# Sample queries on 32-row strips and a batched retention norm in a hybrid attention/retention step

## The diff under test

It does four things.

1. The sample queries times states are taken for two sequences at once. The 64 sample rows are cut into two halves of 32 rows (sequences 0 to 3 and 4 to 7); the sequences are taken in the order 0, 4, 1, 5, ... (`ORD`, also for loading and storing the states), and at each even b two sequences, one of each half, are multiplied into partitions 0 to 31 and 32 to 63 of bank 5, with 32-column query tiles. At odd b nothing of this is left.
2. The cross probabilities times values go the same way, with 32-column tiles on four strips of 32 partitions: two halves of the rows times even and odd heads. `cpz` gets its own place with room for all sequences and is zeroed before the keys; `vb_used` is gone; the last values have their own place; VectorE takes the result out instead of ScalarE.
3. The outputs O0 to O3 and OI are copied to `ON` by ScalarE. VectorE takes only mean and variance of each, out of `ON`.
4. The scale chain runs once per head for all five tiles (five columns), at the end of chunk C, with one square root; then five instructions scale `ON` in place.

```diff
+ORD = [b for g in range(DEC_B // 2) for b in (g, g + DEC_B // 2)]
+HB = NS // 2
@@ TensorE, cross @@
-                for b in range(DEC_B):
-                    pe.wait_ge(cpz_ready, DEC_B * l + b + 1)
-                    pe.wait_ge(v_in[b], 16 * (l + 1))
-                    for h in range(XH):
-                        for m in range(2):
-                            mm = pe.matmul(bk[0:NS, h * P:(h + 1) * P], cpz[:, b % 2, 4 * m + 2 * (h % 2) + h // 2],
-                                           Vb[b][:, m, h * P:(h + 1) * P], start=((b, h, m) == (0, 0, 0)), stop=((b, h, m) == last))
+                for b in range(DEC_B // 2):
+                    pe.wait_ge(cpz_ready, DEC_B // 2 * l + b + 1)
+                    for n in (b, b + DEC_B // 2):
+                        pe.wait_ge(v_in[n], 16 * (l + 1))
+                    for m in range(2):
+                        for pair in range(2):
+                            for odd in range(2):
+                                for g in range(2):
+                                    at, h = NS * odd + HB * g, 2 * pair + odd
+                                    mm = pe.matmul(bk[at:at + HB, pair * P:(pair + 1) * P], cpz[:, b, g, 4 * m + 2 * odd + pair],
+                                                   Vb[b + DEC_B // 2 * g][:, m, h * P:(h + 1) * P],
+                                                   start=((b, m, pair) == (0, 0, 0)), stop=((b, m, pair) == last))
@@ TensorE, retention_step @@
-                    if m == 0:
-                        pe.wait_ge(state_in[b % 4], 32 * h + (16 * (b // 4) + 16))
+                    if m == 0 and b % 2 == 0:
+                        for n in (b, b + 1):
+                            pe.wait_ge(state_in[n % 4], 32 * h + (16 * (n // 4) + 16))
+                            wait_apart()
                         for k in range(2):
-                            mm = pe.matmul(bank[5][0:NS, :], qz[:, k, b], Wst[:, b % 4, k], start=False, stop=(b == 7 and k == 1))
+                            for n in (b, b + 1):
+                                half = slice(HB * (ORD[n] // 4), HB * (ORD[n] // 4) + HB)
+                                mm = pe.matmul(bank[5][half, :], qz[:, k, ORD[n]], Wst[:, n % 4, k], start=False, stop=(b == 6 and k == 1))
@@ ScalarE, gates_step and c_evac @@
-                    act.wait_ge(var_ready, plan.st["gn"] + 1 + 5 * h + int(name[1]))
-                    act.activation(stat[:, 66:67], stat[:, 65:66], ACT.Sqrt).then_inc(std_ready, 1)
+                    act.wait_ge(*is_full(stage, name, i))
+                    copy(ON[:, int(name[1])], bank_of(stage, name)[:, :]).then_inc(FREE(stage, name), 1)
...
-                act.wait_ge(var_ready, plan.st["gn"] + 5 + 5 * h)
-                act.activation(stat[0:NS, 66:67], stat[0:NS, 65:66], ACT.Sqrt).then_inc(std_ready, 1)
+                act.wait_ge(*is_full(stage, "OI", i))
+                copy(ON[0:NS, NT], bank_of(stage, "OI")[0:NS, :]).then_inc(FREE(stage, "OI"), 1)
+                act.wait_ge(var_ready, plan.st["gn"] + 1 + h)
+                act.activation(stat[:, 101:106], stat[:, 96:101], ACT.Sqrt).then_inc(std_ready, 1)
@@ VectorE, cross @@
+                do(v.memset(cpz, 0.0))
                 for b in range(DEC_B):
                     v.wait_ge(*is_full(st, f"K{b}1"))
...
-                do(v.memset(cpz, 0.0))
-                for b in range(DEC_B):
-                    at = slice(b * DEC_T, (b + 1) * DEC_T)
-                    if b >= 2:
-                        v.wait_ge(vb_used, 7 * l + b - 1)
-                        v.memset(cpz[:, b % 2, :, at.start - 2 * DEC_T:at.stop - 2 * DEC_T], 0.0)
-                    v.tensor_copy(cpz[:, b % 2, :, at], pr[:, :, at]).then_inc(cpz_ready, 1)
+                for b in range(DEC_B // 2):
+                    for g in range(2):
+                        n = b + DEC_B // 2 * g
+                        ins = v.tensor_copy(cpz[:, b, g, :, b * DEC_T:(b + 1) * DEC_T], pr[:, :, n * DEC_T:(n + 1) * DEC_T])
+                    ins.then_inc(cpz_ready, 1)
...
+                v.wait_ge(*is_full(st, "OS"))
+                for odd in range(2):
+                    ins = v.tensor_copy(heads[:, :, odd], os[NS * odd:NS * odd + NS, 0:2 * P].rearrange("p (a n) -> p a n", a=2))
+                do(ins.then_inc(FREE(st, "OS"), 1))
@@ VectorE, group norm @@
+            def group_stats(c):
+                r = rows(c)
+                do(v.bn_stats(bn[0:r, 0:6], ON[0:r, c]))
+                do(v.bn_aggr(stat[0:r, 48 + 2 * c:50 + 2 * c], bn[0:r, 0:6]))
+
+            def group_norm(h):
+                own, sam = bass.ds(h, 1), bass.ds(h + RH, 1)
+                do(v.tensor_scalar(stat[:, 96:100], stat[:, 49:57:2], qd2[:, own], EPS, ALU.mult, ALU.add))
+                do(v.tensor_scalar(stat[0:NS, 100:101], stat[0:NS, 57:58], qd2[0:NS, sam], EPS, ALU.mult, ALU.add).then_inc(var_ready, 1))
+                v.wait_ge(std_ready, plan.st["gn"] + 1 + h)
+                newton(stat[:, 106:111], stat[:, 96:101], stat[:, 101:106], stat[:, 58:63])
+                do(v.tensor_scalar(stat[:, 106:110], stat[:, 106:110], qd[:, own], None, ALU.mult))
+                do(v.tensor_scalar(stat[0:NS, 110:111], stat[0:NS, 110:111], qd[0:NS, sam], None, ALU.mult))
+                for c in ALL:
+                    r = rows(c)
+                    do(v.tensor_scalar(ON[0:r, c], ON[0:r, c], stat[0:r, 48 + 2 * c:49 + 2 * c], stat[0:r, 106 + c:107 + c],
+                                       ALU.subtract, ALU.mult))
@@ VectorE, end of chunk C @@
-                v.wait_ge(*is_full(stage, "OI", i))
-                group_norm(h, NT, bank_of(stage, "OI"), FREE(stage, "OI"))
+                v.wait_ge(*is_drained(stage, "OI", i))
+                group_stats(NT)
+                group_norm(h)
```

More of the change, by code:

```diff
@@ L258, in make_plan @@
             plan.add("retZ", body)
-            sqrt("gn", RH * 5)
+            sqrt("gn", RH)
             weights("rout", 8)
@@ L286, in build @@
         cst = sb("cst", [P, NCONST])
-        stat = sb("stat", [P, 96])
+        stat = sb("stat", [P, 112])
         bn = sb("bn", [P, 12])
@@ L349, in build @@
         kTb = [ckT, R1[:, qz_at + 8 * 4 * NS:qz_at + 8 * 4 * NS + XH * MEM].rearrange("p (h n) -> p h n", h=XH)]
-        cpz = Px.rearrange("p h n -> p (h n)").rearrange("p (s a n) -> p s a n", s=2, a=8)
+        cpz = R1[:, 5 * XW:5 * XW + 2 * DEC_B // 2 * 8 * HB].rearrange("p (b g a n) -> p b g a n", b=DEC_B // 2, g=2, a=8)
         cqz = R1[:, qz_at:qz_at + 8 * 4 * NS].rearrange("p (h b n) -> p h b n", h=XH, b=DEC_B)
@@ L356, in build @@
         Vb = [qc[:, 0:2], qc[:, 2:4], Vm, KVb[:, 0], KVb[:, 1], KVb[:, 2],
-              ckT.rearrange("p h m -> p (h m)").rearrange("p (m n) -> p m n", m=2), qc[:, 0:2]]
+              ckT.rearrange("p h m -> p (h m)").rearrange("p (m n) -> p m n", m=2),
+              cpT.rearrange("p a n -> p (a n)").rearrange("p (m n) -> p m n", m=2)]
         c = Carve(R1)
@@ L364, in build @@
         kdec, rstate, Wst = c.take(2, RK), c.take(2, RV), c.take(4, 2, RV)
-        qz, zm, rdec = c.take(2, DEC_B, NS), c.take(DEC_B, NS), c.take(P + NS)
+        qz, zm, rdec = c.take(2, DEC_B, HB), c.take(DEC_B, NS), c.take(P + NS)
         kzb = split[:, 0:4 * RK].rearrange("p (s n) -> p s n", s=2)
@@ L823, in cross @@
                 bk = bank_of(st, "OS")
[L824 to L834 removed]
+                last = (DEC_B // 2 - 1, 1, 1)
+                for b in range(DEC_B // 2):
[10 more added lines that the diff above has]
+                                                   start=((b, m, pair) == (0, 0, 0)), stop=((b, m, pair) == last))
                 mm.then_inc(FULL(st, "OS"), 1)
@@ L1329, in cross @@
                 ins.then_inc(FREE(st, "SS"), 1)
-                act.wait_ge(vb_used, 7 * l + 1)
                 load_v(7)
-                act.wait_ge(*is_full(st, "OS"))
-                copy(Ox[0:NS, :], bank_of(st, "OS")[0:NS, :]).then_inc(FREE(st, "OS"), 1)
                 act.wait_ge(*is_full(st, "oS"))
@@ L1876, in values_step @@
                     for k in range(2):
-                        ins = v.tensor_tensor(qz[:, k], qkT[:, k, SEQ:SEQ + NS].unsqueeze(1).to_broadcast([P, DEC_B, NS]), zm, ALU.mult)
+                        for g in range(2):
+                            q = qkT[:, k, SEQ + HB * g:SEQ + HB * (g + 1)].unsqueeze(1).to_broadcast([P, DEC_B // 2, HB])
+                            ins = v.tensor_tensor(qz[:, k, 4 * g:4 * g + 4], q, zm[:, 0:4, 0:HB], ALU.mult)
                     do(ins.then_inc(qz_ready, 1))
@@ L1883, in batch_keys @@
             def batch_keys(h, b):
-                keys, col = QK[:, NT, RK:2 * RK], kz[:, bass.ds(DEC_B * h + b, 1)]
+                keys, col = QK[:, NT, RK:2 * RK], kz[:, bass.ds(DEC_B * h + ORD[b], 1)]
                 do(v.tensor_scalar(kzb[:, b % 2, 0:RK], keys, col, None, ALU.mult))
@@ L1904, in gates_step @@
                         return
-                    c = int(name[1])
-                    v.wait_ge(*is_full(stage, name, i))
```

(3 more changed lines are left out.)

21 lines of the change are left out of this document (7 added, 14 removed).

## The program it belongs to

```python
def cross_attend(x, g, w_q, w_o, mem_k, mem_v):
    q = (rmsnorm(x, g) @ w_q).reshape(bsz, t, X_HEADS, X_HEAD_DIM)
    s = jnp.einsum('bthd,bmhd->bhtm', q, mem_k) * (X_HEAD_DIM ** -0.5)
    p = jax.nn.softmax(s, axis=-1)
    o = jnp.einsum('bhtm,bmhd->bthd', p, mem_v).reshape(bsz, t, X_WIDTH)
    return x + o @ w_o
...
def retention_chunk(state, q, k, v, log_g):
    inner = jnp.einsum('bhts,bshe->bthe', scores * decay, v)
    cross = jnp.einsum('bthd,bhde->bthe', q * q_decay, state)
    new_state = exp(t * log_g) * state + jnp.einsum('bshd,bshe->bhde', k * k_decay, v)
    return new_state, inner + cross

def ret_output(x, o, g, w_out):
    on = standardize(o).reshape(bsz, t, R_V_WIDTH)
    return x + (jax.nn.silu(g) * on) @ w_out
```

## The kernel as it stood

| | |
|---|---|
| median of 3 runs | 3649.72 us (3648.15 to 3651.83) |
| the profiled execution's own time | 3649.56 us |
| its span | 3647.7 us |
| busy: TensorE / weight loads / VectorE / ScalarE / GpSimd | 94% / 73% / 29% / 26% / 29% |
| mean granted TensorE clock | 0.976 |
| one head (start of L861 to the next head's) | 205.2 us |

### Profiler output for the unedited kernel

How to read it: one execution, slowest core, us unless ns; L and a number is a source line. 1 busy time by engine, 2 the same in 40 slices (tenths; PEclk the granted TensorE clock), 3 DMA queues, 4 the chain that set the end, 5 groups by cost and what they waited for, 6 DMA issues and landing times.

```text
span 3647.7 us, 43664 instructions
## 1 busy us (share of the span) xinstructions
PE 3425.9 (94%) x15505; PEld 2672.8 (73%) x15505; DVE 1059.5 (29%) x1920; ACT 945.1 (26%) x1465; POOL 1065.1 (29%) x444
## 2 busy tenths in 40 slices
PE   6899999999988889999999999999999989999877
PEld 5687777777877677685867777685867768788766
DVE  3401243332131432414132322404142340212234
ACT  4422343232232232121212112121212121212232
POOL 5542232322322123232323223232323223333211
PEclk9899999999999899999999999999999999999988
DMA  7333222223222333333334333333333344422231
GB/s 247 101 99 90 72 65 58 70 71 122 82 79 75 99 107 103 118 113 112 117 109 125 95 114 100 116 116 112 119 110 124 112 140 143 137 73 83 74 100 69
DMA packets 211747, 380.59 MB, mean 104 GB/s; under 512 B 20449, under 2 KB 59233, under 8 KB 207521
## 3 DMA queue, kind: packets, MB, share of 16 engines
q1 hardware_dynamic: 137744, 233.34, 20.6%
q10 hardware_dynamic: 73824, 144.84, 11.9%
HBM read 318.95 MB, written 60.16 MB: 104 GB/s over the span
## 4 chain that ended last, share of the span: by engine, by line
PE 72%; DVE 8%; issue 1%; ACT 1%; DVEq 1%; ACTq 0%
PE bank L544 17%; PE bank L546 16%; PE bank L545 16%; PE bank L548 4%; PE bank L549 4%; PE bank L861 2%; DVE R L1766 2%; PE bank L870 2%; PE bank L560 2%; PE bank L579 2%; DVE R L1764 1%; PE bank L909 1%; PE bank L905 1%; PE bank L831 1%; DVE stat L1507 1%
## 5 line engine op out<-in xcount | busy, mean ns | idle before, releaser
L521 POOL TENSOR_TENSOR w_lo<-w_raw,w_hi 128x1024 fp32r<-128x1024 f32 x440 | 1064.9, 2422 | 2537.6 <-ACT w_hi L967 2537.2
L544 PE MATMUL bank<-w_hi,xT_hi 128*128 128x512 f32 (+1 forms) x2880 | 1165.7, 405 | 21.3 <-DVE xT_sample L1532 9.2
L546 PE MATMUL bank<-w_hi,xT_lo 128*128 128x512 f32 (+1 forms) x2880 | 1124.7, 391 | 0.0
L545 PE MATMUL bank<-w_lo,xT_hi 128*128 128x512 f32 (+1 forms) x2880 | 1123.9, 390 | 0.0
L967 ACT ACTIVATE w_hi<-w_raw 128x1024 fp32r<-128x1024 f32 x440 | 465.5, 1059 | 1785.2 <-PE bank L549 1641.4
L544 PEld LDWEIGHTS bank<-w_hi,xT_hi 128*128 128x128 f32 x2880 | 546.2, 190 | 160.4 <-issue 29.2
L545 PEld LDWEIGHTS bank<-w_lo,xT_hi 128*128 128x128 f32 x2880 | 546.6, 190 | 116.3 <-issue 11.5
L546 PEld LDWEIGHTS bank<-w_hi,xT_lo 128*128 128x128 f32 x2880 | 545.7, 189 | 115.2
L548 PE MATMUL bank<-w_hi,xT_sample 128*128 128x512 f32 (+1 forms) x816 | 328.7, 403 | 4.8 <-DVE R L1764 4.8
L549 PE MATMUL bank<-w_lo,xT_sample 128*128 128x512 f32 (+1 forms) x816 | 317.1, 389 | 0.0
L979 ACT ACTIVATE R<-bank 128x512 f32<-128x512 f32 (+5 forms) x304 | 158.0, 525 | 364.0 <-PE bank L560 257.5
(11 more groups left out here) (171 smaller groups left out, 2469.7 us busy)
## 6 DMA issues: line engine op xcount, KB each, us to landing
w_raw<-in_w_in_ret SPq DMA_DIRECT2D x128, 512.0 KB, 3.7
w_raw<-in_w_in_even SPq DMA_DIRECT2D x80, 512.0 KB, 3.6
w_raw<-in_w_in_ret SPq DMA_DIRECT2D x128, 256.0 KB, 2.9
R<-in_state_ret ACTq DMA_DIRECT2D x64, 512.0 KB, 4.8
out_ret_state_sample<-R ACTq DMA_DIRECT2D x64, 512.0 KB, 3.1
w_raw<-in_w_out_ret SPq DMA_DIRECT2D x64, 512.0 KB, 3.6
w_raw<-in_w_out_even SPq DMA_DIRECT2D x32, 512.0 KB, 3.6
mix_scratch<-R ACTq DMA_DIRECT2D x16, 576.0 KB, 3.8
```

The costliest lines, as they stand in the source:

```text
L521: pool.tensor_tensor(wlo[:, s], raw[:, s], whi[:, s].bitcast(F32), ALU.subtract).then_inc(lo_ready, 1)
L544: pe.matmul(acc, th[:, k, tok], hi[:, kk, 0:width], start=first, stop=False)
L545: pe.matmul(acc, th[:, k, tok], lo[:, kk, 0:width], start=False, stop=False)
L546: mm = pe.matmul(acc, tl[:, k, tok], hi[:, kk, 0:width], start=False, stop=last)
```

## A guess before measuring

The prediction took TensorE, 72% of the span, as the bound. Retention's 58.6 us and cross attention's 14.4 made 73 us off 3649.56, leaving 3576 us (chance 0.68), range 3558 to 3604.

## Measured

Faster: a run takes 1.8% less time than it did.

| | before | after |
|---|---|---|
| median | 3649.74 us (4 runs, 3648.15 to 3651.83) | 3581.97 us (4 runs, 3580.04 to 3584.79) |
| profiled execution, span | 3649.56, 3647.7 us | 3580.66, 3578.9 us |
| one head (the first) | 205.2 us | 198.8 us |

The ratio is 0.9816 (95% interval 0.9804 to 0.9828): 1.8% faster, 67.8 us by the medians, 68.8 by the spans. Forecast were 73.

A forecast was written before the change was run, and what follows sets the result against it.

The forecast's parts named there:

- Even and odd places: Sample queries in chunk C: an even place stays at 1.86 us, an odd one loses 2.06 us; 8.24 us per head.
- Rival C: Sample queries and cross attention: 32-column strips don't pair at all; 3655 us, no change; chance 0.08.
- B: Sample queries and cross attention: strict order of strips, an even place takes 5 passes' time; 3593 us; chance 0.10.
- Waits for bank 7: State updates at W30 and W50: waits of 3.4 us per head fall to 1.6, so 1.8 us come off.
- rival D: End of chunk C dearer: scalings at 0.81 us, one VectorE SBUF instruction held up to 1.68 us; 3601 us; chance 0.09.
- Chunk C: Sample queries and bank 7 waits in chunk C together: 10.0 us per head come off.
- The end of chunk C: TensorE's waits in front of chunk A: 2.8 us per head added in seven heads, 1.8 us in the last.
- Retention: All eight heads, chunk C's gain less the added waits at its end: 58.6 us saved.
- Cross attention: Two layers, cross probabilities times values on strips, less zeroing and other costs: 7.2 us saved per layer, 14.4 in all.
- Rival E: Sample queries and cross attention: array emptied at each change of strip; 3733 us, slower; chance 0.05.
- At nothing: State loads, ScalarE's copies and the smaller query masks: no cost in time, lying beside TensorE or landing early enough.

The follow-up runs named there:

- the run with another order: Changed kernel with each strip's products issued together before the next strip's, in the sample queries and the cross attention: 3587.69 us.
- part 2 alone: Kernel before with only the cross probabilities times values on four strips, their zeroed tile cleared ahead of the keys: 3631.01 us, ratio 0.9955.
- part 1 alone: Kernel before with only two sequences' queries on 32-row strips, norm and cross attention as before: 3664.1 us, ratio 1.0041.

## Review

### Why the prediction was right, point by point

- **Even and odd places.** Forecast: 1.86 us for an even place, 2.06 us less at an odd one. Measured 1.84 us, and 3.55 without a second strip. At the odd places the forecast gave too much: 2.05 us came off at W10, but 1.86 at W30 and W50 and 1.80 at W70 (waits left out), 60.6 us in all in place of 65.9. The state update with no query product ahead still took 0.72 us there (1464.60 and 1485.87 above); the 0.46 of the prediction was read at W71. So the 0.20 us are not simply the price of changing the form; what they are stays open. Rival C falls with that. B falls too: its 5 passes' time would be 2.3 us. The rule of the Trainium skill, "TensorE: Matmul & The Clock Gate", Part 3 (The mechanism), that matmuls begin and end strictly in program order, doesn't agree with the 1.84 us, nor with the states of the run with another order; that order isn't without effect shows in its cross products.
- **Waits for bank 7.** Forecast 1.6 us per head left, 12.8 in all, nearly all of it at W50. Measured 13.0 (1.36 at W50 of seven heads, 3.5 in the last), and with the copy ahead of `hi` 1.1. The prediction saw the L1507 of 1.68 us, but didn't ask how much of the old waits it makes up. GpSimd's timeline in the kernel before, beside the earlier trace rows:

```profile
1471.26 2.38 POOL L521 TENSOR_TENSOR w_lo<-w_raw,w_hi 128x1024 fp32r<-128x1024 f32 x1 [9.36 <-ACT w_hi L967]
```

L1507 ends at 1473.65, GpSimd at 1473.64. In seven heads the L1507 of `O1` took 1.7 us and that of `O2` 2.1, in the last head just under 1 us each, always until GpSimd's subtraction ended, against 0.16 us where none ran. That is 1.5 and 1.9 us more, on the way to waits of 1.05 and 2.40 us (in the last head 0.8 more each, and waits of 0.95 and 2.30). How long the waits would be without it no run shows. In the changed kernel the small instructions stand where no subtraction runs and take at most 0.23 us each, so that half of rival D didn't come either.

- **Chunk C:** 80 us forecast, 79.4 measured, and this is partly luck: 60.6 at the odd places and 14.4 of waits are 75.0. Some 3 us more came off because the kernel before ran slow behind W50 in two heads and the changed one in none, which the prediction didn't count; the last 1 us is spread over many products.
- **The end of chunk C** is the term that was too small: 21.4 us forecast, 24.7 measured. In seven heads 3.4 us stand against 2.8. The scalings took 3.05 us, not 2.8 (0.546 us each, not 0.49), and the third tile waited 1.65 us in place of 1.4; the first waited 0.81, forecast 0.9. After each of the two idle stretches the first product's successor comes 0.34 us later, not 0.23, and the sample rows' products start 0.35 us late. The last head paid 0.7 us, not 1.8. Rival D's 0.81 us per scaling didn't come. The prediction gave no row for the 1.8 us of the last head; there TensorE stood 7.0 us before and 7.7 after.
- **Retention:** 54.7 us (79.4 - 24.0 - 0.7) against 58.6.
- **Cross attention:** 14.9 us against 14.4, by terms that partly cancel: L838 took 5.7 and 6.0 us, not 7; the zeroing 2.2 us, not 1.85, and in the second layer the scores lost 2.8 us at half clock, where 1 was allowed. So close a hit is luck as well: the stretch up to the first head varies by 4 us with the same code, and part 2 alone gave 17.1 us.
- **Rival E** is refuted by the same rows as C. **At nothing:** TensorE waited for no state; the copies lay beside it but for the one that W50 waits for.

54.7 + 14.9 - 0.8 = 68.8 us of span. The 73 of the forecast miss it by 4 us, nearly all of it at the end of chunk C.

What the prediction did not see is how little of the gain belongs to the strips by themselves: alone they are slower. It costed the new norm's wait at W30 and W50 for the kernel as a whole and so came out right, but its sum by parts (66 us for the queries, 14 for the waits) doesn't hold for the parts alone.

### What to carry to other kernels

Before taking work off the bounding engine, ask what it covers: look at when the buffer behind it comes free, and shorten that chain in the same change. When a chain is gathered into one place, move all of it that is ready earlier (a finished accumulator, a square root with its table load) out of that place; here that was worth more than 20 us. Alternate products over column strips, rather than giving all of one strip first: with four passes to a strip it made no difference here, with eight it did.

### What the runs showed of the hardware that was not expected

- A longer wait can cost more than its length. Behind each of the 16 waits of 2.8 to 4.3 us at W30 and W50 of part 1 alone TensorE's granted clock was 0.53 to 0.75 over the next 6 us. Behind those of 2.3 to 2.4 us in the kernel before it was 0.72 in two heads and 1.00 in six, behind those of about 1 us always 1.00. What tells the two heads from the six is not shown. Alone, the strips lost some 30 us to it.
- A small VectorE instruction on SBUF (L1507, one column) was held until GpSimd's subtraction ended, 1.7 and 2.1 us in place of 0.16 in seven of the eight heads.
- Four strips of 32 columns ran side by side (47 passes in 2 us at half clock), with eight passes of a strip issued in a row only about two did (20 passes; the 64-column tiles of the kernel before, one at a time, had 11).
- A float32 scaling of 512 columns out of SBUF took 0.546 us, out of PSUM 0.81.
